# Reordered waits in the projection, router and start-up stages of a two-block transformer kernel

### Which function is being tuned?

```python
mod = jax.nn.silu(c) @ w_ada[l] + b_ada[l]
shift_m, scale_m, gate_m, shift_f, scale_f, gate_f = [m[:, None, :] for m in jnp.split(mod, 6, axis=-1)]
h = rmsnorm(x, g_pre_mix[l]) * (1.0 + scale_m) + shift_m
proj = h @ w_in[l]
rq, rk, rv, rg, aq, ak, av = jnp.split(proj, split_at, axis=-1)
...                       # retention of rq, rk, rv gated by rg; dilated attention of aq, ak, av
mixed = jnp.concatenate([y_ret, y_att], axis=-1) @ w_out[l]
x = x + gate_m * rmsnorm(mixed, g_post_mix[l])
h = rmsnorm(x, g_pre_ffn[l]) * (1.0 + scale_f) + shift_f
moe = expert_choice_moe(h, w_router[l], w_gate_e[l], w_up_e[l], w_down_e[l])
x = x + gate_f * rmsnorm(moe, g_post_ffn[l])

def expert_choice_moe(h, w_router, w_gate, w_up, w_down):
    affinity = jax.nn.softmax((h @ w_router).astype(jnp.float32), axis=-1)
    gates, idx = lax.top_k(jnp.swapaxes(affinity, 1, 2), cap)     # 16 experts, 32 tokens each
    xe = h[b_idx, flat_idx].reshape(B, E, cap, D)
    a = jnp.einsum('becd,edf->becf', xe, w_gate)
    u = jnp.einsum('becd,edf->becf', xe, w_up)
    ye = jnp.einsum('becf,efd->becd', jax.nn.silu(a) * u, w_down)
    ye = ye * gates[..., None].astype(ye.dtype)
    ...                                                           # scattered back and added
```

### What was edited?

Six orders change. At the start, VectorE waits for the decay logits and computes from them ahead of tile 1 of `hn`, and TensorE does 5 instead of 4 `w_ada` products ahead of the first transposes. In the input projection the products of a column piece go part by part over all k instead of half by half, those of a row piece tile by tile, and a piece gives its two slots back together at its end. In the router both tiles are transposed ahead of all logits, and ScalarE writes `hn_split` ahead of `hT`. The ranks are copied from PSUM to SBUF ahead of the one-hot comparison, and the gather waits for `gated` as well as for `onehot_rounded`.

```diff
--- before.py
+++ after.py
@@ -658,10 +658,11 @@
                         S["router_full"], 16)
                 square_sum(x[:, t, :], t, ms, unread(t))
             for t in range(NT):
+                act.wait_ge(S["h_moe"], t + 1)
+                activation(hn_split[:, 0, t, :], hn[:, t, :], ACT.Copy).then_inc(S["hn_hi"], 1)
                 act.wait_ge(S["first_T"], t + 5)
                 activation(hT[:, 0:4, t * P:(t + 1) * P], PS[:, 4 + 2 * t, :].rearrange("p (k n) -> p k n", k=4),
                            ACT.Copy).then_inc(S["first_hT"], 1)
-                activation(hn_split[:, 0, t, :], hn[:, t, :], ACT.Copy).then_inc(S["hn_hi"], 1)
             act.wait_ge(S["logits"], 1)
             act.wait_ge(S["logits_max"], 1)
             for t in range(NT):
@@ -899,11 +900,12 @@
             stt(silu_c, c_tanh, 1.0, c_col, ALU.add, ALU.mult)
             ts(c_wide, wide_of(silu_c, 32), 0.5, None, ALU.mult).then_inc(S["c_wide"], 1)
 
-            dve.wait_ge(S["row_roots"], norm_turn("pre1"))
-            ts(hn[:, 1, :], x[:, 1, :], ms[:, 1:2], None, ALU.mult).then_inc(S["xn"], 1)
             dve.wait_ge(S["decay_full"], 32)
             ts(lg_m, lgt, 0.0, None, ALU.min)
             stt(lg_a, lg_m, -2.0, lgt, ALU.mult, ALU.add).then_inc(S["lg_abs"], 1)
+
+            dve.wait_ge(S["row_roots"], norm_turn("pre1"))
+            ts(hn[:, 1, :], x[:, 1, :], ms[:, 1:2], None, ALU.mult).then_inc(S["xn"], 1)
 
             def ada_row(chunk, bias):
 
@@ -1051,10 +1053,10 @@
             tt(count[0:NE, :], count[0:NE, :], chosen[0:NE, :], ALU.mult)
             ts(affT[0:NE, :], count[0:NE, :], 1.0, None, ALU.subtract).then_inc(S["selected"], 1)
             dve.wait_ge(S["select_T"], 2)
+            dve.run(V.tensor_copy, place.rearrange("p t e -> p (t e)"), PS[:, 2, 0:NT * NE])
             for t in range(NT):
-                last = tt(onehot_rounded[:, t, :, :], con("cap_iota").unsqueeze(1).to_broadcast([P, NE, CAP]),
-                   wide_of(PS[:, 2, t * NE:t * NE + NE], CAP), ALU.is_equal)
-            last.then_inc(S["selected"], 1)
+                tt(onehot_rounded[:, t, :, :], con("cap_iota").unsqueeze(1).to_broadcast([P, NE, CAP]),
+                   wide_of(place[:, t, :], CAP), ALU.is_equal)
             for t in range(NT):
                 last = tt(gated[:, t, :, :], onehot_rounded[:, t, :, :].bitcast(F32), wide_of(aff[:, t, :], CAP), ALU.mult)
             last.then_inc(S["selected"], 1)
@@ -1354,7 +1356,7 @@
                     if i % KT == KT - 1:
                         pe.drain().then_inc(S["ada_done"], 1)
 
-            for i in range(4):
+            for i in range(5):
                 ada_product(i)
             pe.wait_ge(S["ident_full"], 16)
             pe.wait_ge(S["xn"], NT)
@@ -1363,7 +1365,7 @@
                     last = nc.tensor.transpose(PS[:, k // 2, (k % 2) * TOK + t * P:(k % 2) * TOK + (t + 1) * P],
                                                hn[:, t, k * P:(k + 1) * P], ident)
             last.then_inc(S["first_T"], 1)
-            ada_products(4, 4)
+            ada_products(5, 3)
             pe.wait_ge(S["pre_full"], 80)
             nc.tensor.transpose(PS[:, 5, 0:KT], g_pre_rows, ident[0:KT, 0:KT])
             pe.wait_ge(S["ada_row"], 1)
@@ -1372,50 +1374,40 @@
             last.then_inc(S["first_T"], 1)
             pe.wait_ge(S["h_pre"], 2)
 
-            def in_half(name, half):
-
-                full(POS_IN[name] + half)
-                return [(k, slot(POS_IN[name] + half, 4, 512)[:, k % 4, :]) for k in range(4 * half, 4 * half + 4)]
-
-            def in_columns(name, bank, half):
-
-                for k, w in in_half(name, half):
-                    for part in range(4):
+            def in_columns(name, bank, parts):
+
+                pos = POS_IN[name]
+                for part in parts:
+                    for k in range(KT):
+                        if part == 0 and k % 4 == 0:
+                            full(pos + k // 4)
                         last = mm(PS[:, bank + part // 2, (part % 2) * TOK:(part % 2) * TOK + TOK],
-                                  w[:, part * P:(part + 1) * P], hT[:, k, :], start=(k == 0 and part % 2 == 0),
-                                  stop=(k == KT - 1 and part % 2 == 1), skip_group_check=True)
-                last.then_inc(S["slot_used"], 1)
-
-            def in_rows(name, bank, half):
-
-                for k, w in in_half(name, half):
-                    for t in range(NT):
-                        last = mm(PS[:, bank + t, :], hT_tile(k, t), w, start=(k == 0), stop=(k == KT - 1))
-                last.then_inc(S["slot_used"], 1)
-
-            def gate_rows_of(t, halves_):
-
-                for half in halves_:
-                    for k, w in in_half("rg", half):
-                        last = mm(PS[:, 4 + t, :], hT_tile(k, t), w, start=(k == 0), stop=(k == KT - 1))
+                                  slot(pos + k // 4, 4, 512)[:, k % 4, part * P:(part + 1) * P], hT[:, k, :],
+                                  start=(k == 0), stop=(k == KT - 1))
                 return last
 
-            def piece_end():
+            def in_rows(name, bank, t, ks=range(KT)):
+
+                pos = POS_IN[name]
+                for k in ks:
+                    if t == 0 and k % 4 == 0:
+                        full(pos + k // 4)
+                    last = mm(PS[:, bank + t, :], hT_tile(k, t), slot(pos + k // 4, 4, 512)[:, k % 4, :],
+                              start=(k == 0), stop=(k == KT - 1))
+                return last
+
+            def piece_end(last):
+                last.then_inc(S["slot_used"], 2)
                 pe.drain().then_inc(S["piece_done"], 1)
 
-            for half in range(2):
-                in_columns("ak", 4, half)
-            piece_end()
+            piece_end(in_columns("ak", 4, range(4)))
             pe.wait_ge(S["relb_full"], 32)
             mm(PS[0:SW_H, 6, 0:3 * P], relb[:, :], bucket[0:BUCKETS + 1, :], start=True, stop=True).then_inc(S["rep"], 1)
             ada_products(8, 4)
-            for half in range(2):
-                in_columns("aq", 0, half)
-            piece_end()
+            piece_end(in_columns("aq", 0, range(4)))
             ada_products(12, 4)
-            for half in range(2):
-                in_rows("av", 2, half)
-            piece_end()
+            in_rows("av", 2, 0)
+            piece_end(in_rows("av", 2, 1))
             pe.wait_ge(S["cols_copied"], 1)
             pe.wait_ge(S["in_copied"], 1)
 
@@ -1464,17 +1456,15 @@
                 if h >= 1:
                     att_av(h - 1)
                 if h == 0:
-                    in_columns("rqk", 0, 0)
+                    in_columns("rqk", 0, (0, 1))
                 elif h == 1:
-                    in_columns("rqk", 0, 1)
-                    piece_end()
+                    piece_end(in_columns("rqk", 0, (2, 3)))
                     ada_products(19, 3)
                 elif h == 2:
                     pe.wait_ge(S["cols_copied"], 2)
                     in_rows("rv", 0, 0)
                 elif h == 3:
-                    in_rows("rv", 0, 1)
-                    piece_end()
+                    piece_end(in_rows("rv", 0, 1))
                 elif h == 4:
                     ada_products(22, 2)
                     pe.wait_ge(S["in_copied"], 3)
@@ -1492,11 +1482,11 @@
                                 last = mm(PS[:, t, g * P:(g + 1) * P], decay[:, g, st * TOK + t * P:st * TOK + (t + 1) * P],
                                           rv[:, st, g * P:(g + 1) * P], start=(st == 0), stop=(st == NT - 1))
                     last.then_inc(S["ret_y"], 1)
-                    gate_rows_of(0, (0, 1)).then_inc(S["rg_done"], 1)
+                    in_rows("rg", 4, 0).then_inc(S["rg_done"], 1)
                 else:
-                    gate_rows_of(1, (0,))
+                    in_rows("rg", 4, 1, range(4))
             att_av(ATT_H - 1)
-            gate_rows_of(1, (1,)).then_inc(S["rg_done"], 1)
+            in_rows("rg", 4, 1, range(4, KT)).then_inc(S["rg_done"], 1)
             pe.drain().then_inc(S["slot_used"], 2)
 
             def y_turn(k, t, bank):
@@ -1537,10 +1527,10 @@
                 for k in range(KT):
                     last = nc.tensor.transpose(PS[:, 4 + 2 * t + k // 4, (k % 4) * P:(k % 4 + 1) * P], hn[:, t, k:D:KT], ident)
                 last.then_inc(S["first_T"], 1)
-                if t == 0:
-                    pe.wait_ge(S["router_full"], 16)
-                    pe.wait_ge(S["const_full"], 48)
-                pe.wait_ge(S["first_hT"], 4 + 2 * (t + 1))
+            pe.wait_ge(S["router_full"], 16)
+            pe.wait_ge(S["const_full"], 48)
+            pe.wait_ge(S["first_hT"], 4 + 2 * NT)
+            for t in range(NT):
                 for k in range(KT):
                     last = mm(PS[:, 0, t * NE:(t + 1) * NE], hT_tile(k, t), w_router[:, k, :], start=(k == 0),
                               stop=(k == KT - 1))
@@ -1565,7 +1555,6 @@
```

(1 more changed line is left out.)

### Where does the old version spend its time?

The page is one execution under the profiler, slowest core; times in us unless marked ns, Lnnn a source line. Parts: engine busy times, 40 slices in busy tenths (PEclk is TensorE's granted clock), DMA queues, the critical chain, the costliest instruction groups (busy, mean ns, idle before and its releaser), DMA issues.

```text
span 2544.4 us, 33208 instructions
## 1 busy us (share of the span) xinstructions
PE 1967.4 (77%) x12475; PEld 1372.9 (54%) x12475; DVE 889.1 (35%) x1220; ACT 660.2 (26%) x925; POOL 30.9 (1%) x56
## 2 busy tenths in 40 slices
PE   7886655565656565564999888899979988889997
PEld 4554111111111111112999866799869987668995
DVE  1234000000000000001666645666545656565664
ACT  2111000000000000002444443444434444434443
POOL 0000000000000000000000000000000000000000
PEclk8997877877787777777999997899989999889998
DMA  9961999999999999997555532355435544234551
GB/s 353 335 244 67 398 428 427 427 428 428 427 427 427 427 428 427 428 428 303 191 172 191 159 106 83 116 198 179 155 127 178 198 149 150 73 127 158 173 181 50
DMA packets 173475, 659.76 MB, mean 259 GB/s; under 512 B 9859, under 2 KB 106924, under 8 KB 142388
## 3 DMA queue, kind: packets, MB, share of 16 engines
q1 hardware_dynamic: 166316, 648.71, 65.8%
q10 hardware_dynamic: 6696, 7.40, 1.0%
q0 software_dynamic: 352, 2.11, 0.2%
HBM read 655.55 MB, written 2.64 MB: 259 GB/s over the span
## 4 chain that ended last, share of the span: by engine, by line
issue 91%; PE 5%; DMA 2%; POOL 1%; SPq 0%; DVE 0%; ACTq 0%; POOLq 0%; ACT 0%; PEldq 0%; DVEq 0%; PEld 0%
PE PS L1384 2%; DMA ring<-in_w_ada 1%; PE PS L1633 1%; PE PS L1393 1%; PE PS L1344 1%; POOL arena L524 0%; SPq L407 0%; PE PS L1867 0%; DMA mod_rows<-wide 0%; POOL ms L524 0%; POOL head_ms L524 0%; PE PS L1425 0%; DVE arena L178 0%; POOLq L523 0%; PE PS L1443 0%
## 5 line engine op out<-in xcount | busy, mean ns | idle before, releaser
L178 DVE TENSOR_TENSOR units<-ring,units 128x1024 fp32r<-128x1024 f32 (+2 forms) x384 | 466.4, 1215 | 356.7 <-ACT units L178 330.7
L1633 PE MATMUL PS<-hT_split,units 128*128 128x256 f32 x4416 | 549.3, 285 | 7.4 <-DVE units L178 7.3
L1633 PEld LDWEIGHTS PS<-hT_split,units 128*128 128x128 f32 x4416 | 545.8, 193 | 14.3 <-issue 7.5
L178 ACT ACTIVATE units<-ring 128x1024 fp32r<-128x1024 f32 (+2 forms) x384 | 404.0, 1052 | 544.0 <-PE PS L1633 527.4
L178 ACT ACTIVATE arena<-PS 128x256 f32<-128x256 f32 (+3 forms) x251 | 119.5, 476 | 1045.2 <-PE PS L1603 319.7
L178 DVE SCALAR_TENSOR_TENSOR arena<-arena,PS 128x256 f32<-128x256 f32 (+2 forms) x142 | 80.6, 568 | 886.2 <-ACT arena L178 545.9
L1595 PE MATMUL PS<-moe_ring,arena 128*32 128x512 f32 x1280 | 215.5, 810 | 154.1 <-DMA moe_ring<-in_w_gate_e 79.8
L1633 PE MATMUL PS<-units,hT_split 128*128 128x512 f32 (+2 forms) x1344 | 311.8, 392 | 16.3 <-DVE hT_split L178 11.0
L1633 PEld LDWEIGHTS PS<-units,hT_split 128*128 128x128 f32 x1344 | 255.4, 193 | 64.8 <-issue 11.0
L1633 PE MATMUL PS<-units,hid_split 128*128 128x512 f32 x1056 | 255.4, 391 | 0.0
L1595 PEld LDWEIGHTS PS<-moe_ring,arena 128*32 128x32 f32 x1280 | 41.1, 130 | 320.0 <-DMA moe_ring<-in_w_gate_e 121.8
(11 more groups left out here) (186 smaller groups left out, 988.2 us busy)
## 6 DMA issues: line engine op xcount, KB each, us to landing
moe_ring<-in_w_gate_e SPq DMA_DIRECT2D x48, 2048.0 KB, 25.8
ring<-in_w_down_e SPq DMA_DIRECT2D x48, 2048.0 KB, 26.3
ring<-in_ffn_wi SPq DMA_DIRECT2D x88, 1024.0 KB, 5.4
ring<-in_w_up_e SPq DMA_DIRECT2D x32, 2048.0 KB, 26.2
moe_ring<-in_w_up_e SPq DMA_DIRECT2D x32, 2048.0 KB, 26.3
ring<-in_ffn_wo SPq DMA_DIRECT2D x44, 1024.0 KB, 4.9
ring<-in_w_in SPq DMA_DIRECT2D x40, 1024.0 KB, 5.4
ring<-in_w_gate_e SPq DMA_DIRECT2D x16, 2048.0 KB, 27.2
```

Of the source, the lines that this page charges most:

```text
L178: return instruction(*args, **kwargs)
L1633: passes = [mm(out, lhs[i], rhs[j], start=start and i + j == 0, stop=stop and i == 1, **flags) for i, j in ((0, 0), (0, 1), (1, 0))]
```

### How long did it take before?

| what | value |
|---|---|
| time, median of 3 runs | 2547.57 us (2546.16 to 2550.65) |
| the profiled execution's own time | 2546.16 us |
| its span | 2544.4 us |
| mean granted TensorE clock | 0.873 |
| TensorE matmul busy (PE) | 1967.4 us, 77% |
| VectorE busy (DVE) | 889.1 us, 35% |
| ScalarE busy (ACT) | 660.2 us, 26% |
| DMA | 659.76 MB, mean 259 GB/s |

### What did the forecast say?

Weight DMA and ring slots pace the kernel before about 100 us, the experts' weight stream from 250 us, keeping earlier lateness. 7 us plus the router's 1 us makes 8 us: 2555.5 us, from 2550.5 to 2561.

### Did it help?

The kernel now needs 0.65% more time.

The changed kernel took 2564.14 us (median of 4 runs, 2562.63 to 2569.51), the kernel before beside it 2548.26 us (4 runs, 2546.16 to 2550.65). The ratio is 1.0065, with a 95% interval of 1.005 to 1.0082: slower by about 16 us. In a second timing, with 10 runs of the changed kernel and 31 of the one before, the ratio was 1.0036 (1.0024 to 1.0049), with medians of 2562.46 and 2550.74 us. So the sign is clear in both timings, and the size is not: 16 us (12.7 to 20.9) in the first, 9 us (6.1 to 12.5) in the second.

The account below looks back on a forecast made before the run.

Parts of the forecast that it names:

- What bounds the end: From 250 us experts' weights stream at 423 GB/s, DMA engines wholly busy, only after the router; earlier lateness is kept.
- The late transposes: Start-up: VectorE's decay-logit wait moves transposes from 18.15 to about 27.7 us; first products end 5.9 us late.
- Lateness at the av piece: Input projection: late start and joint slot release give 5 to 9 us, mostly 7, of lateness at 100 us.
- The hole in the DMA traffic: DMA engines, half idle at 46 to 51 us: hole grows about 7 us, some 2 us more behind next piece.
- TensorE already waited before av: Input projection: av waits for its weights at 79.11 us today, so lateness was taken as 5 to 9 us.
- The router: Before the experts: early turning saves about 0.7 us; gather waits 1.46 us for gated, copy about 0.2; net 1 slower.
- The sum: Whole kernel: 7 us of lateness before 100 us plus 1 us in the router, 8 us slower.

### Why the direction was right and the size too small

**The main cause.** The slowdown comes from the start-up and the input pieces together: with only these two in place the kernel took 0.43% more than the kernel before (0.28 to 0.57%), 11.0 us, while with only the router's edits it took 0.09% more (-0.06 to 0.23%), which is not clear of zero. The fastest executions say the same: 2546.22 and 2548.34 us in two sets of the kernel before and 2548.83 with only the router's edits, but 2556.71 with start-up and pieces and 2558.61 in the changed kernel. What the two do is to leave the DMA engines without work while weights are still wanted. The windows show it, the kernel before first and the changed one second (length, busy PE, PEld, DVE, ACT, POOL, clock, DMA share, GB/s):

```profile
45.00:50.00 5.00, 5.00 (x24) 4.39 (x24) 0.00 (x0) 0.00 (x0) 0.00 (x0) 1.00 0.66 218
50.00:55.00 5.00, 4.89 (x37) 1.23 (x36) 0.00 (x0) 1.50 (x2) 0.00 (x0) 1.00 0.68 213
55.00:60.00 5.00, 5.00 (x24) 4.41 (x24) 0.00 (x0) 0.00 (x0) 0.00 (x0) 1.00 1.05 329
```

```profile
45.00:50.00 5.00, 5.00 (x25) 4.41 (x24) 0.66 (x1) 0.63 (x1) 0.00 (x0) 1.00 0.03 11
50.00:55.00 5.00, 5.00 (x24) 4.38 (x24) 0.00 (x0) 0.00 (x0) 0.00 (x0) 1.00 0.00 0
55.00:60.00 5.00, 4.89 (x37) 1.22 (x35) 0.00 (x0) 1.50 (x2) 0.00 (x0) 1.00 0.61 196
```

By what the DMA share lacks to 1, the DMA engines stood idle between 45 and 60 us for 3.3 us in the kernel before (3.5 in a second profile), for 9.5 us with the start-up edits alone, 7.2 with the pieces' alone, and 11.8, 12.2 and 12.1 us in the three profiles with both. The experts then started 11.4 us late in one pair of profiles (265.45 against 254.08) and 11.7 us late in another (274.22 against 262.52), and the DMA engines, which move 426 to 428 GB/s in every slice of the page from the 6th to the 18th, before and after, had no room to catch up.

**What bounds the end: right.** The prediction said that what is late before the experts is kept. Both pairs of profiles show it: 11.4 us at the experts' start and 17.8 us at the end, 11.7 and 14.3 us in the second pair. Two profiles of the unchanged kernel before show it too: 8.4 us apart at the experts' start, 8.7 us at the end.

**The late transposes: right.** VectorE's wait for the decay logits ended at 26.36 us and the transposes started at 27.77, forecast 27.7. The first piece began 6.3 us late, forecast 5.9; with the start-up edits alone the kernel took 4.6 us more (1.5 to 7.4). With VectorE's order put back but the fifth `w_ada` product left ahead of the transposes, the first piece began at 33.44 us, as in the kernel before (33.53), so it is the wait for the decay logits that makes it late.

**Lateness at the av piece: too small, and here the forecast failed.** The forecast took 5 to 9 us, mostly 7, of lateness for the whole stretch before 100 us. av, the third piece of the input projection, was 11.0 us late in the first pair (90.11 against 79.11) and 11.2 in the second (97.14 against 85.90). The hole in the DMA traffic was sized about right: 7 us were forecast behind the first piece and 8.5 measured, some 2 us behind the next and 0.4 measured in the first pair (a share of 0.92 at 75 to 80 us). These 8.9 us are most of the 11.0; the rest was not traced. That the 7 came near the 8.5 is partly luck: the forecast took it from the 7 us by which the first piece gives back its first slot later, but with the pieces' edits alone the idle time grew by only 3.9 us, and with the start-up edits alone by 6.2. Wrong was to take less than the sum of the holes on the ground that TensorE already waited before av, 5.69 us in the kernel before. That wait depends on when the slots of av are issued, and the issue depends on the end of the piece before it. When that end moved from 68.88 to 77.06 us, the first slot went out at 77.09 instead of 62.00. The wait moved along and was not used up: it is 6.17 us in the changed kernel, and 12.34 against 5.17 us in the second pair. Also missed was the chain inside the second piece. Its two slots are issued together at 55.63 us, the second half is first used at 64.71, and 12.35 us of products are still to come behind that, so that the piece ends 8.2 us late and not 5.2.

**The router: right as traces, not visible in the time.** Turning both tiles first took 0.8 us off (forecast 0.7), the wait for the gated matrix and the copy of the ranks put 1.8 us on before the gather (forecast 1.7), 1 us net. By the experts' start less was left of it: from the router's first transposes to there took 42.5 and 42.8 us in the kernel before, 43.3 and 43.2 us in the changed one. The timings around it can't resolve 1 us: +2.3 us (-1.5 to +5.9) with the router's edits alone, where the medians are 6.4 us apart, and +11.0 us without them against +9.2 us with them.

**Behind the experts' start: not in the sum.** From the experts' first product to the end the kernel before took 2290.3 and 2290.6 us, the changed one 2296.8 and 2293.2 us. 3.1 us of the first difference are the last products of the experts, which ran at a granted clock of 0.54, close to the level of 1.2 GHz, instead of 1.00, 2.4 GHz:

```profile
1194.30:1201.00 6.70, 6.70 (x8) 2.52 (x8) 0.00 (x0) 0.00 (x0) 0.00 (x0) 0.54 1.08 364
```

```profile
1181.60:1185.30 3.70, 3.67 (x8) 1.44 (x8) 0.00 (x0) 0.00 (x0) 0.00 (x0) 1.00 1.06 382
```

The first window is of the changed kernel, the second of the kernel before. Another 2.7 us lie in the first layer of the second block (227.8 against 225.2 us between the additions to x before and behind its mixer). All ten profiles side by side:

| kernel | av starts, us | experts start, us | from there to the end, us | experts' last products, us |
|---|---|---|---|---|
| before | 79.11 | 254.08 | 2290.3 | 3.70 |
| before, second profile | 85.90 | 262.52 | 2290.6 | 3.70 |
| start-up edits alone | 90.68 | 266.81 | 2290.6 | 3.70 |
| joint release alone | 86.73 | 264.80 | 2291.0 | 3.70 |
| router's edits alone | 78.57 | 256.41 | 2290.6 | 3.70 |
| order of products and joint release | 85.69 | 264.30 | 2294.4 | 5.65 |
| changed, decay logits behind hn again | 87.59 | 264.60 | 2296.9 | 6.77 |
| changed, with the router of before | 89.94 | 267.83 | 2291.2 | 3.70 |
| changed | 90.11 | 265.45 | 2296.8 | 6.77 |
| changed, second profile | 97.14 | 274.22 | 2293.2 | 5.14 |

The longer end and the slower last products stand only in rows that have the new order of products, in four of five, and in none of the five others. That is too few to call the order their cause, and how an edit that acts before 220 us could reach them was not shown. The 2.7 us don't follow it: the same stretch took 227.3 us with joint release alone, and 225.4 us in the second profile of the changed kernel. The cause stays open.

**The sum, and how sure it is.** The forecast added 7 us before 100 us and 1 us in the router, 8 us. The 17.8 us between the first two spans are 10.6 us at the router's first transposes (11.0 at av), 0.8 us from there to the experts, and 6.4 us behind. In the first timing the difference was 0.65% (0.50 to 0.82%), in the second 0.36% (0.24 to 0.49%). The second, 9.2 us, comes near the 8 us forecast, but not by the forecast's working, for av was 11.2 us late there as well; why the two timings differ is not known. The executions of the kernel before alone ran from 2548.3 to 2560.5 us in the second. How the 11 us split between start-up and pieces is also open: alone they measured 4.6 us (1.5 to 7.4) and 1.0 us (-2.6 to +4.6), joint release without the new order of products 3.6 us (1.0 to 6.4). Their sum is less than what they cost together, but the intervals overlap.

### What carries over to other kernels?

When weights come through a ring in a fixed order, the moment at which a slot is given back is what counts: follow it from release to issue to landing to the end of the next piece. Giving two slots back together instead of one by one cost 3.6 us here (1.0 to 6.4). An idle wait of TensorE for a transfer is slack only if the transfer's issue stays where it is. Before an instruction is moved behind another wait, look up when that wait ends and who waits for the instruction: here a few small values that were not needed for the first product held up all transposes by 9.6 us. Look at the single executions before trusting a median: with only the router's edits ten of them fell into two groups, near 2551 and near 2558 us, and the median moved by 6.4 us while the comparison of all of them gave 2.3 us (-1.5 to +5.9).

### What did the runs show of the hardware?

The kernel before is not as repeatable in its first 100 us as its first times suggested. In two profiles the experts started at 254.08 and 262.52 us, and the two part between 56 and 70 us: SyncE's queue moved 5.00 MB in one and 3.64 MB in the other, while ScalarE's queue took 11.5% and 26.4% of the engines' time for 0.57 and 0.71 MB of small packets. Four issues of 1 MB on SyncE took 3.26 us in the first and 11.79 us in the second, so SyncE itself was held up, and it issued the first slot of av at 65.55 us instead of 62.00. What held it up is not shown.

The Trainium skill, page "DMA: Bandwidth & Descriptors", section "Queues, rings and completion order", says that each DMA engine takes turns between the queues that have work, a packet at a time. The two windows go that way, with more packets of ScalarE's queue (459 against 370) and fewer of SyncE's (656 against 973), but the counts alone don't account for it: 89 more stand against 317 fewer, and by the shares of time each of ScalarE's packets took about 1.8 times as long in the second profile. Why the same program falls one way or the other was not tried.
